# A transformer block on 8 cores: the own tokens' half is normed first, the u and q projections move between the two halves of the keys, and their ring slots are refilled ahead of the others

## The chip, the cores and the metric

The kernel runs on all eight cores of one Trainium2 chip. Each core runs the same program on its own data and writes its own 64 rows of the output; nothing is exchanged between the cores. The metric is the device time in microseconds of the slowest core, and lower is better. A run also has about 2 us outside the span from the first to the last instruction.

## The reference, cut to what matters

The block is a macaron transformer block over 512 tokens of width 1024, in float32:

```python
x = layer_norm(x, ln_in_g, ln_in_b)
h = x * (1.0 + mod(0, 1)) + mod(0, 0)
x = layer_norm(ALPHA * x + 0.5 * mod(0, 2) * swiglu(h, ffn1_w_in[l], ffn1_w_out[l]), ln1_g[l], ln1_b[l])
h = x * (1.0 + mod(1, 1)) + mod(1, 0)
y = token_mixer(h, w_mix_in[l], ...)
x = layer_norm(ALPHA * x + mod(1, 2) * y, ln2_g[l], ln2_b[l])
h = x * (1.0 + mod(2, 1)) + mod(2, 0)
x = layer_norm(ALPHA * x + 0.5 * mod(2, 2) * swiglu(h, ffn2_w_in[l], ffn2_w_out[l]), ln3_g[l], ln3_b[l])
```

The token mixer takes one projection of h, `z = h @ w_mix_in`, and splits it into: `u` (512 columns, into a causal mean pooling), `q` (512 columns), three pairs of keys and values (compressed, selected, window; 128 columns each), 24 columns of attention gates, and 2048 columns of branch gates. The compressed keys and values go through a small two-layer network with a GELU. Keys and values are needed for all 512 tokens; `u`, `q` and both sorts of gates are needed only for the tokens that a core writes.

## The kernel before, in words

**Who computes what.** Up to the keys and values every core works on all 512 tokens (first norm, first FFN, second norm, keys and values). The host rolls the tokens for each core, so that the core's own 64 tokens are always the last ones, 448 to 511, with the 16 tokens before them as the halo of the pooling. From there on a core works on its 64 own tokens alone: u, q, gates, attention, mixing, second FFN.

**Halves.** The end of the first FFN, the norm behind it and the keys run in two halves of 256 tokens, `part(0)` and `part(1)`, so that TensorE has the first half's keys to compute while VectorE, ScalarE and GpSimd norm the second half. The normed tile is `X`; `h_own` (L1619, L1620) is made from it for the 64 + 16 own and halo tokens, and `x_own` for the residual; both need the second half. The semaphore `own_made` tells that both are there.

**TensorE's order around the change.** It is written out by hand. `keys_and_values` (two halves of keys, 8 k-steps of 12 matmuls each, L602 to L604; then the values for four tiles of 128 tokens, L719 to L724); the compression matmuls (L835, 32 of them, into bank 0); the projections of u and q from ring tiles 0 to 7 (L847, and L819/L820 through `project`); 16 small matmuls for the attention gates (L854); the transposes of the compressed hidden row (L825, waits for `cmp_act`) and of q (`q_twice`); the second compression layer (L909, L913); the first scores (L873); and then attention mixed with the branch gates (L819/L820), the pooling product (L952), branches, mix-out, and FFN 2.

**The GELU chain.** When the compression matmuls are done, ScalarE squares (L1219), VectorE forms the argument (L1657, L1658), ScalarE loads a table and takes the tanh (L1221), VectorE multiplies (L1660, signals `cmp_act`), TensorE transposes, VectorE copies (L1667), and L909 can run.

**The ring.** All weights from w_mix_in's u and q columns on (111 tiles, mostly 128 x 1024, 512 KB) come through a ring of 32 slots. The slots are buffers whose first owner has finished: 8 slots of the first FFN's h (`SLOTS_H1`, tiles 0 to 7, loaded during the end of the first FFN), 2 of its activations, 4 in `X`, 6 in the split weights, 8 in the keys' h and 4 more weight slots. Tile i goes to slot i % 32. The sync engine's queue (SP) issues them in order; `ring_panel` (L469) waits for `ring_used >= i - 31` when a slot is used again, and TensorE raises `ring_used` by one with each tile that it has used. Ahead of certain tiles SP also waits for the first owners: `own_made` and `h_hi_done` ahead of tile 10, the low parts, `panels_used` for the keys and the splits ahead of tile 14, and the end of the values ahead of tile 20. Tile 8 is the first branch gate tile, 9 the pooling weight, 10 to 24 more branch gates, 25 to 32 the two branches, 33 to 40 mix-out, and 41 to 110 FFN 2.

Of the kernel before, what the change touches and what calls it, by code (L numbers as in the profile page):

```python
# [21 lines left out]
F32 = mybir.dt.float32  # L22
F32R = mybir.dt.float32r
ALU = mybir.AluOpType
# [4 lines left out]
P = 128  # L29
D = 1024  # L30
T = 512
# [38 lines left out]
S_EARLY, Q_EARLY = 7, 6  # L70
Q0 = 4
# [99 lines left out]

MORE_LOADS = {B_KV + i: 1 for i in range(GROUP)}
# [7 lines left out]
def part(h):  # L180
    return slice(HALF * h, HALF * h + HALF)

# [22 lines left out]
def build(nc, xT, cols, ada_w, ada1, ffn1_in, ffn1_out, kv_w, w1, w2, pos, ident_in,  # L205
          core_in, dist_in, ln_rows_in, mix_w, gate_w, pool_w, branch_a, branch_b, mixout_w, ffn2_in, ffn2_out, out):
    with ExitStack() as ctx:
# [38 lines left out]
        q_twice = at("q_twice", [P, HPG, 2, HEAD], B + 6144)  # L246
# [202 lines left out]
        def _(sp):  # L449
# [82 lines left out]
            for i in range(SLOTS_H1, N_RING):  # L532
                if i == SLOTS_H1 + SLOTS_ACT:

                    sp.wait_ge(own_made, 1)
                    sp.wait_ge(h_hi_done, 3 * KT)
                if i == SLOTS_H1 + SLOTS_ACT + SLOTS_X:
# [6 lines left out]
                if i == SLOTS_H1 + SLOTS_ACT + SLOTS_X + SLOTS_W:  # L544

                    sp.wait_ge(panels_used, N_PANELS)
# [11 lines left out]
        def _(gp):  # L558
# [12 lines left out]
            def low(h, m):  # L571
                gp.wait_ge(h_hi_done, KT * (h + 1) + m + 1)
                gp.tensor_tensor(k_lo[:, m, part(h)], hh[:, m, part(h)], k_hi[:, m, part(h)].bitcast(F32),
# [24 lines left out]
        def _(pe):  # L598
# [69 lines left out]
            def turned_sums(h):  # L668
                for i, added in enumerate((sum_half, q_half)):

                    pe.wait_ge(added, h + 1)
                    for t in range(2):
                        to = HALF * i + P * t
                        ins = pe.transpose(psum[:, SUM_BANK, to:to + P], scr[:, i, HALF * h + P * t:HALF * h + P * t + P],
                                           ident[:, :])
# [18 lines left out]
            def keys_and_values():  # L694

                for h in range(2):
                    for k in range(KT):
                        by, count = low_ready(h, k)
                        if by == "dve":
                            pe.wait_ge(h_low_dve, count)  # L700
                        else:
                            pe.wait_ge(h_low_pool, count)
                        if h == 0 and k % 2 == 0:
                            pe.wait_ge(split_done, B_KV + k // 2 + 1)
                        for m in range(GROUP):
                            ins = product(psum[:, GROUP_BANK[m], part(h)], k // 2, GROUP * (k % 2) + m,
                                          k_hi[:, k, part(h)], k_lo[:, k, part(h)], k == 0, k == KT - 1)
                        if h == 1 and k % 2 == 1:
                            ins.then_inc(panels_used, 1)
                        if h == 0:  # L710
                            beside(1, k)
# [3 lines left out]
                for t in range(TT):  # L715
                    o_ = psum[:, V_BANK[t // 2], 2 * P * (t % 2):2 * P * (t % 2) + 2 * P].rearrange("p (v c) -> p v c", v=2)
# [11 lines left out]
            def first_ffn():  # L728
# [46 lines left out]
                for h in range(2):  # L775
                    pe.wait_ge(z_done, LATE - 1 + h)
                    k = 0
                    for j, kn in enumerate(OUT_SPLIT):
# [3 lines left out]
                        for kk in range(kn):  # L782
                            ins = product(psum[:, 5 - h, part(h)], p % 4, kk, act_hi[:, k, part(h)],
                                          act_lo[:, k, part(h)], k == 0, k == FT - 1)
# [22 lines left out]
            keys_and_values()  # L807


            def landed(i):  # L810

                pair = range(i - i % 2, min(i - i % 2 + 2, N_RING))
                pe.wait_ge(ring_landed[i % RING // 2], 32 * (i // RING) + 16 * len(pair))
                return ring[i % RING]

            def project(i, tokens, b, first, last, width=D, col=0):

# [1122 lines left out]
```

## Time and profile before

| | |
|---|---|
| Median of 3 runs | 608.35 us (607.61 to 673.06) |
| Profiled execution, its own time | 608.16 us |
| Its span (core 0, the slowest) | 606.4 us |
| Spans of the 8 cores | 599.9 to 606.4 us |
| TensorE busy | 583.8 us (96%) |
| VectorE, ScalarE, GpSimd busy | 288.7, 178.1, 203.5 us |
| DMA queue of the weights | 139.63 MB, 69.8% of the engines' time |
| The chain that ended last | PE 86%, DMA 9%, DVE 2% |

Times are counted from the span's start. The profile calls TensorE PE (its weight loads PEld), VectorE DVE, ScalarE ACT, GpSimd POOL, and SyncE SP. "Idle before <- X" is how long an engine stood before an instruction, and what it then waited for. In the stretches, the numbers behind the limits are the busy microseconds of each engine (with the count of instructions), then the granted clock of TensorE as a share of full speed, the busy share of the 16 DMA engines, and GB/s.

### The profile page before, as it was taken

What the parts mean: (1) busy time and instruction counts of PE and PEld (TensorE: products, weight loads), DVE (VectorE), ACT (ScalarE), POOL (GpSimd) and SP (SyncE); (2) the same over time, 40 slices, a digit from 0 to 9 for tenths busy, and PEclk for the clock granted to TensorE, in tenths of its full rate; (3) what the DMA queues carried; (4) which work ended last, traced back from release to release, by engine and by line L of the source; (5) the groups of instructions that cost most, each with busy time, mean ns of one, the idle gap of its engine ahead of it and who ended that gap; (6) DMA issues with size and microseconds to landing.
All of it is one profiled execution on the core that took longest, in us unless ns stands there. A gap on an engine that the chain in (4) does not pass through costs nothing.

```text
span 606.4 us, 7874 instructions; the slowest of 8 cores (599.9 to 606.4 us)
## 1 busy us (share of the span) xinstructions
PE 583.8 (96%) x3150; PEld 436.7 (72%) x3150; DVE 288.7 (48%) x487; ACT 178.1 (29%) x266; POOL 203.5 (34%) x101
## 2 busy tenths in 40 slices
PE   7999998999999999999999999999999999999964
PEld 3777887888888888888888888899987644533311
DVE  2553598656556556556338461137950721321002
ACT  3443843232232232232222222216601422210010
POOL 0333446444444444444444454327730000000000
PEclk9799998899999999999999999999999999999998
DMA  8992767646546546556466677326799999999993
GB/s 226 341 322 74 242 203 216 206 157 216 179 166 215 176 167 216 175 173 201 165 201 198 205 281 252 93 73 206 269 302 328 366 326 327 339 327 321 339 330 128
DMA packets 49908, 140.21 MB, mean 231 GB/s; under 512 B 5328, under 2 KB 10320, under 8 KB 48464
## 3 DMA queue, kind: packets, MB, share of 16 engines
q1 hardware_dynamic: 49728, 139.63, 69.8%
q8 instruction: 25, 0.41, 0.3%
q10 hardware_dynamic: 144, 0.08, 0.1%
q14 instruction: 11, 0.09, 0.0%
HBM read 139.42 MB, written 0.26 MB: 230 GB/s over the span
## 4 chain that ended last, share of the span: by engine, by line
PE 86%; DMA 9%; DVE 2%; POOL 1%; ACT 1%; SPq 1%; issue 1%; DVEq 0%; ACTq 0%
PE psum L602 21%; PE psum L603 20%; PE psum L604 20%; PE psum L819 11%; DMA ring<-in_ffn_out 3%; DMA ring<-in_ffn_in 3%; PE psum L617 2%; DMA ada_first<-in_ada 2%; PE psum L630 1%; PE psum L847 1%; PE psum L893 1%; PE psum L835 1%; PE psum L825 1%; DMA ada_raw<-in_ada_w 1%; POOL w_lo L568 1%; DVE acc L1482 1%
## 5 line engine op out<-in xcount | busy, mean ns | idle before, releaser
L568 POOL TENSOR_TENSOR w_lo<-raw,w_hi 128x1024 fp32r<-128x1024 f32 x74 | 185.4, 2507 | 235.7 <-ACT w_hi L1051 235.5
L602 PE MATMUL psum<-h_hi,w_hi 128*128 128x512 f32 x352 | 139.5, 396 | 0.0
L603 PE MATMUL psum<-h_lo,w_hi 128*128 128x512 f32 x352 | 138.1, 392 | 0.0
L604 PE MATMUL psum<-h_hi,w_lo 128*128 128x512 f32 x352 | 138.0, 392 | 0.0
L1482 DVE SCALAR_TENSOR_TENSOR acc<-ada_raw,cact,acc 128x512 f32<-128x512 f32 x98 | 111.0, 1168 | 40.4 <-DMA ada_raw<-in_ada_w 40.2
L1051 ACT ACTIVATE w_hi<-raw 128x1024 fp32r<-128x1024 f32 x74 | 77.8, 1052 | 52.6 <-PE psum L604 45.2
L602 PEld LDWEIGHTS psum<-h_hi,w_hi 128*128 128x128 f32 x352 | 66.8, 190 | 16.1 <-issue 2.5
L604 PEld LDWEIGHTS psum<-h_hi,w_lo 128*128 128x128 f32 x352 | 66.6, 189 | 14.2
L603 PEld LDWEIGHTS psum<-h_lo,w_hi 128*128 128x128 f32 x352 | 66.7, 190 | 13.6
L602 PE MATMUL psum<-act_hi,w_hi 128*128 128x512 f32 (+1 forms) x198 | 72.9, 368 | 0.0
L604 PE MATMUL psum<-act_hi,w_lo 128*128 128x512 f32 (+1 forms) x198 | 72.4, 366 | 0.0
L603 PE MATMUL psum<-act_lo,w_hi 128*128 128x512 f32 (+1 forms) x198 | 72.4, 365 | 0.0
L1497 DVE SCALAR_TENSOR_TENSOR scr<-scr,psum 128x512 f32<-128x512 f32 x22 | 15.0, 684 | 58.5 <-ACT scr L1121 58.5
L604 PEld LDWEIGHTS psum<-act_hi,w_lo 128*128 128x128 f32 x198 | 37.3, 189 | 6.1
L603 PEld LDWEIGHTS psum<-act_lo,w_hi 128*128 128x128 f32 x198 | 37.4, 189 | 6.0
L602 PEld LDWEIGHTS psum<-act_hi,w_hi 128*128 128x128 f32 x198 | 37.4, 189 | 5.9
L819 PE MATMUL psum<-ring,h 128*64 128x512 f32 (+1 forms) x96 | 39.0, 559 | 2.1 <-DMA ring<-in_ffn_out 1.0
L1115 ACT ACTIVATE act_hi<-scr 128x512 fp32r<-128x512 f32 x21 | 13.3, 632 | 88.6 <-DVE scr L1502 88.6
L820 PE MATMUL psum<-ring,h 128*64 128x512 f32 (+1 forms) x96 | 39.0, 559 | 0.0
L819 PEld LDWEIGHTS psum<-ring,h 128*64 128x64 f32 x96 | 12.7, 137 | 26.0 <-issue 22.2
L1121 ACT ACTIVATE scr<-psum 128x512 f32<-128x512 f32 x22 | 13.1, 594 | 56.7 <-PE psum L604 56.7
L819 PE MATMUL psum<-ring,actT 128*64 128x512 f32 x44 | 20.7, 600 | 5.3 <-DMA ring<-in_ffn_out 5.3
(287 smaller groups left out, 728.2 us busy)
## 6 DMA issues: line engine op xcount, KB each, us to landing
ada_raw<-in_ada_w SPq DMA_DIRECT2D x112, 256.0 KB, 4.5
raw<-in_ffn_in SPq DMA_DIRECT2D x44, 512.0 KB, 4.0
ring<-in_ffn_in SPq DMA_DIRECT2D x32, 512.0 KB, 8.4
ring<-in_mix_w SPq DMA_DIRECT2D x24, 512.0 KB, 8.4
ring<-in_ffn_out SPq DMA_DIRECT2D x22, 512.0 KB, 17.0
ada_first<-in_ada SPq DMA_DIRECT2D x8, 1024.0 KB, 15.3
raw<-in_ffn_out SPq DMA_DIRECT2D x16, 448.0 KB, 3.6
ring<-in_ffn_in SPq DMA_DIRECT2D x16, 384.0 KB, 16.2
```

Source lines behind the costliest of these rows:

```text
L568: gp.tensor_tensor(w_lo[:, p % 4, :], raw[:, p % 2, :], w_hi[:, p % 4, :].bitcast(F32), ALU.subtract).then_inc(split_done, 1)
L602: pe.matmul(o_, w_hi[:, wslot, ws], xh, start=first, stop=False)
L603: pe.matmul(o_, w_hi[:, wslot, ws], xl, start=False, stop=False)
L604: return pe.matmul(o_, w_lo[:, wslot, ws], xh, start=False, stop=last)
L617: ins = pe.matmul(psum[:, 6, 2 * m:2 * m + 2], acc[:, n % ADA_SLOTS, m * P:(m + 1) * P], ones[:, 0:2], start=True, stop=True)
L819: pe.matmul(psum[0:OWN, b, 0:half], tokens, w[:, col:col + half], start=first, stop=last)
L820: return pe.matmul(psum[OWN:2 * OWN, b, 0:half], tokens, w[:, col + half:col + width], start=first, stop=last)
L1051: act.activation(w_hi[:, p % 4, :], raw[:, p % 2, :], ACT.Copy).then_inc(split_hi, 1)
L1115: act.activation(act_hi[:, c - 1, :], scr[:, (c - 1) % 2, :], ACT.Copy).then_inc(act_hi_done, 1)
L1121: act.activation(scr[:, c % 2, :], bank(b), ACT.Tanh, scale=0.5).then_inc(tanh_done, 1)
L1482: dve.scalar_tensor_tensor(a, ada_raw[:, b, :], sc, a, ALU.mult, ALU.add).then_inc(ada_used, 1)
L1497: dve.scalar_tensor_tensor(scr[:, c % 2, :], scr[:, c % 2, :], 1.0, bank(b), ALU.add, ALU.mult).then_inc(gated, 1)
```

## The change

Four things are changed together.

1. `tokens_of(h)` is `part(1 - h)`: the half with the own tokens is normed first and its keys are computed first.
2. VectorE makes `h_own` right after the first normed half; `own_made` now counts to 2 (`h_own`, then `x_own`).
3. TensorE computes u and q (`own_inputs`) between the two halves of the keys, in banks 7 and 6 in place of 3 and 2. `q_twice` is copied before the values reach bank 6, and lies in another place. The attention gates move from bank 7 to bank 3.
4. The ring's slots are taken in another order after tile 7: first 8 and 9, then 0 to 7 again, then 10 to 31. `freed_by` and `landed_count` give the waits that belong to it. The waits for first owners move with their slots, from tiles 10, 14 and 20 to tiles 18, 22 and 28.

```diff
+def ring_slot(i):
+
+    return i if i < SLOTS_H1 else RING_LAP[(i - SLOTS_H1) % RING]
...
+def tokens_of(h):
+
+    return part(1 - h)
...
-                if i >= RING:
-
-                    sp.wait_ge(ring_used, i - RING + 1)
-                sp.dma_start(ring[i % RING][:, 0:width], src).then_inc(ring_landed[i % RING // 2], 16)
+                need(sp, ring_used, freed_by(i) + 1)
+                sp.dma_start(ring[ring_slot(i)][:, 0:width], src).then_inc(ring_landed[ring_slot(i) // 2], 16)
...
-                if i == SLOTS_H1 + SLOTS_ACT:
-
-                    sp.wait_ge(own_made, 1)
+                if i == 2 * SLOTS_H1 + SLOTS_ACT:
+
+                    sp.wait_ge(own_made, 2)
                     sp.wait_ge(h_hi_done, 3 * KT)
...
+            def own_inputs():
+
+                pe.wait_ge(own_made, 1)
+                for k in range(KT):
+                    w = landed(R_UQ + k)
+                    for g in range(4):
+                        to = (HALO + OWN) * g
+                        pe.matmul(psum[:, U_BANK, to:to + HALO + OWN], w[:, g * P:(g + 1) * P], h_own[:, k, :],
+                                  start=(k == 0 and g == 0), stop=(k == KT - 1 and g == 3))
+                    for i in range(2):
+                        ins = pe.matmul(psum[OWN * i:OWN * i + OWN, Q_BANK, HALF:], h_own[:, k, HALO:],
+                                        w[:, 512 + 256 * i:768 + 256 * i], start=(k == 0), stop=(k == KT - 1))
+                    ins.then_inc(ring_used, 1)
...
-            keys_and_values()
+            keys(0)
+            own_inputs()
+            keys(1)
+            values()
...
+                dve.wait_ge(xhat_done, 2 * KT)
+                link(dve.tensor_tensor(h_own[:, :, :], X[:, :, OWN0 - HALO:T], over_tokens(mod[:, 0, :], HALO + OWN),
+                                       ALU.mult))
+                dve.tensor_tensor(h_own[:, :, :], h_own[:, :, :], over_tokens(mod[:, 1, :], HALO + OWN),
+                                  ALU.add).then_inc(own_made, 1)
                 normalize(1, 0)
```

The first place is TensorE between the compression matmuls and the first scores (scr is the compressed hidden row, w1v its weights). Before, its last rows are:

```order
L835 MATMUL psum<-w1v,blocks 64x256
L847 MATMUL psum<-h_own,ring_77 128x80 [waits ring_landed0,kv_taken,own_made]
L847 MATMUL psum<-h_own,ring_77 128x80 x3
...
L854 MATMUL psum<-gate_ws,h_own 64x12 [waits gate_ws_landed]
L854 MATMUL psum<-gate_ws,h_own 64x12 x15
L825 MATMUL psum<-ident,scr 128x128 [waits cmp_act]
L825 MATMUL psum<-ident,scr 128x128
L825 MATMUL psum<-ident,q_twice 128x128 [waits q_twice_made]
L825 MATMUL psum<-ident,q_twice 128x128 x3
L909 MATMUL psum<-hidden,w2s 64x31 [waits cmp_hidden_T]
```

In the same place of the changed program stands:

```order
L879 MATMUL psum<-w1v,blocks 64x256
L889 MATMUL psum<-gate_ws,h_own 64x12 [waits gate_ws_landed,kv_taken]
L889 MATMUL psum<-gate_ws,h_own 64x12 x15
L869 MATMUL psum<-ident,scr 128x128 [waits cmp_act]
L869 MATMUL psum<-ident,scr 128x128
L869 MATMUL psum<-ident,q_twice 128x128 x4
L943 MATMUL psum<-hidden,w2s 64x31 [waits cmp_hidden_T]
```

The 8 steps of u and q are gone from between the compression matmuls and the wait for `cmp_act`; the 16 gate matmuls are all that is left there.

The second place is the SP queue behind the attention gates' weights. The names ring_77 to ring_108 are slots 0 to 31. Before:

```order
L469 DMA ring_85<-in_mix_w 128x1024
L469 DMA ring_86<-in_pool_w 128x512
L469 DMA ring_87<-in_mix_w 128x1024 [waits h_hi_done,own_made]
L469 DMA ring_88<-in_mix_w 128x1024
L469 DMA ring_89<-in_mix_w 128x1024
L469 DMA ring_90<-in_mix_w 128x1024
L540 DMA dist<-in_dist 128x512 [waits h_low_pool]
L469 DMA ring_91<-in_mix_w 128x1024 [waits split_done,panels_used]
```

Now:

```order
L495 DMA ring_85<-in_mix_w 128x1024
L495 DMA ring_86<-in_pool_w 128x512
L495 DMA ring_77<-in_mix_w 128x1024 [waits ring_used]
L495 DMA ring_78<-in_mix_w 128x1024 [waits ring_used]
...
L495 DMA ring_84<-in_mix_w 128x1024 [waits ring_used]
L495 DMA ring_87<-in_mix_w 128x1024 [waits h_hi_done,own_made]
...
L566 DMA dist<-in_dist 128x512 [waits h_low_pool]
L495 DMA ring_91<-in_mix_w 128x1024 [waits split_done,panels_used]
```

Eight tiles that need only that TensorE has used a slot stand ahead of those that need the norm and the keys to be done. From tile 40 on the queue reads the same in both programs but for the slots' names: tile i waits until i - 31 tiles are used.

The third place is VectorE between the two normed halves. Before, `X` of one half is followed at once by that of the other:

```order
L1418 SCALAR_TENSOR_TENSOR st<-psum,st 128x2 [waits dve_chain]
L1425 TENSOR_TENSOR X<-X,psum 128x256 [waits rows_ready]
L1427 TENSOR_TENSOR X<-X,psum 128x256 [waits scaled]
L1425 TENSOR_TENSOR X<-X,psum 128x256 [waits rows_ready]
L1427 TENSOR_TENSOR X<-X,psum 128x256 [waits scaled]
```

Now:

```order
L1452 SCALAR_TENSOR_TENSOR st<-psum,st 128x2 [waits dve_chain]
L1459 TENSOR_TENSOR X<-X,psum 128x256 [waits rows_ready]
L1461 TENSOR_TENSOR X<-X,psum 128x256 [waits scaled]
L1498 TENSOR_TENSOR h_own<-X,mod 128x640 [waits xhat_done]
L1500 TENSOR_TENSOR h_own<-h_own,mod 128x640 [waits dve_chain]
L1459 TENSOR_TENSOR X<-X,psum 128x256 [waits rows_ready]
L1461 TENSOR_TENSOR X<-X,psum 128x256 [waits scaled]
```

The two h_own instructions have come in between.

## Rows read from the trace of the kernel before

**Rows 1.** Chain that ended last, core 0, its longest piece: start, us, what
```profile
577.35 18.16 DMA ring<-in_ffn_out
```

**Rows 2.** Timeline of the SP queue, core 0: start, length of the issuing, what
```profile
423.03 0.74 SPq L469 DMA_DIRECT2D ring<-in_pool_w  x1
435.64 2.22 SPq L469 DMA_DIRECT2D ring<-in_mix_w  x4
...
440.31 13.03 SPq L469 DMA_DIRECT2D ring<-in_mix_w  x11
...
485.46 33.35 SPq L469 DMA_DIRECT2D ring<-in_ffn_in  x25
```

**Rows 3.** Stretches of core 0: busy us by engine, clock, DMA share, GB/s
```profile
434.00:436.00 2.00, 2.00 (x19) 2.00 (x19) 1.97 (x3) 1.06 (x1) 2.00 (x2) 1.00 0.13 48
436.00:438.00 2.00, 2.00 (x19) 2.00 (x18) 2.00 (x2) 0.00 (x0) 2.00 (x2) 1.00 0.42 31
438.00:440.00 2.00, 2.00 (x19) 2.00 (x18) 2.00 (x1) 1.09 (x2) 2.00 (x1) 1.00 0.92 283
485.40:524.40 39.00, 38.43 (x215) 16.89 (x216) 7.01 (x20) 9.44 (x19) 0.00 (x0) 1.00 0.99 328
```

**Rows 4.** Timeline of PE, core 0, at the borders of its stages: start, length
```profile
426.51 0.39 PE L602 MATMUL psum<-k_hi,w_hi 128*128 128x256 f32 x1
...
438.26 0.28 PE L719 MATMUL psum<-w_hi,k_hi 128*128 128x256 f32 x1
...
450.07 0.43 PE L835 MATMUL psum<-w1k,blocks 128*64 128x256 f32 x1
...
457.13 1.12 PE L847 MATMUL psum<-h_own,ring 128*128 128x80 f32 x8
...
470.07 1.06 PE L854 MATMUL psum<-gate_ws,h_own 128*64 128x12 f32 x32
471.06 0.44 PE L825 MATMUL psum<-ident,scr 128*128 128x128 f32 x2
```

**Rows 5.** Timeline of ACT, core 0: start of the GELU chain
```profile
457.24 0.38 ACT L1219 ACTIVATE scr<-psum 128x256 f32<-128x256 f32 x1 [6.47 <-PE psum L835]
457.64 1.28 ACT L1221 ACT_TABLE_LOAD   x1
458.94 0.42 ACT L1221 ACTIVATE scr<-scr 128x256 f32<-128x256 f32 x1
```

**Rows 6.** Timeline of DVE, core 0: last multiply of the GELU chain
```profile
459.39 0.42 DVE L1660 SCALAR_TENSOR_TENSOR scr<-scr,psum 128x256 f32<-128x256 f32 x1 [0.98 <-ACT scr L1221]
```

**Rows 7.** Timeline of DVE, core 0: second half's first norm step, and h_own
```profile
423.69 0.42 DVE L1425 TENSOR_TENSOR X<-X,psum 128x256 f32<-128x256 f32 x1 [2.01 <-PE psum L684]
...
431.21 0.82 DVE L1619 TENSOR_TENSOR h_own<-X,mod 128x640 f32<-128x640 f32 x1
432.06 1.24 DVE L1620 TENSOR_TENSOR h_own<-h_own,mod 128x640 f32<-128x640 f32 x1
```

**Rows 8.** Ring tile 10, core 0: its issue, and us from it to landing
```profile
L469 SPq DMA_DIRECT2D ring<-in_mix_w x1: 328/328/328, 435.6 to 435.6; - x1
...
DMA to landing us min/median/max: 4.8/4.8/4.8
```

**Rows 9.** Ring tile 49 (FFN 2), core 0: its issue, and us to landing
```profile
L469 SPq DMA_DIRECT2D ring<-in_ffn_in x1: 328/328/328, 498.4 to 498.4; - x1
...
DMA to landing us min/median/max: 5.4/5.4/5.4
```

**Rows 10.** Ring tile 41, core 1: its issue, and us to landing
```profile
L469 SPq DMA_DIRECT2D ring<-in_ffn_in x1: 328/328/328, 478.9 to 478.9; - x1
...
DMA to landing us min/median/max: 4.1/4.1/4.1
```

**Rows 11.** An early stall of PE, core 0: timeline of PE
```profile
101.59 2.62 PE L617 MATMUL psum<-ones,acc 128*128 128x2 f32 x16 [1.57 <-DVE acc L1482]
```

**Rows 12.** A stretch behind that stall, core 0, columns as in rows 3
```profile
102.00:104.00 2.00, 2.00 (x14) 2.00 (x13) 2.00 (x3) 0.00 (x0) 2.00 (x1) 0.65 0.94 323
```

More of the change, by code:

```diff
@@ L170, with freed_by, landed_count @@
 RING_EARLY = {14 + i: i for i in range(SLOTS_H1)}
+RING_LAP = ([SLOTS_H1 + i for i in range(SLOTS_ACT)] + list(range(SLOTS_H1))
+            + list(range(SLOTS_H1 + SLOTS_ACT, RING)))
+def ring_slot(i):
+    return i if i < SLOTS_H1 else RING_LAP[(i - SLOTS_H1) % RING]
+def freed_by(i):
+    return max((j for j in range(max(i - RING, 0), i) if ring_slot(j) == ring_slot(i)), default=-1)
+def landed_count(i):
+    last = min(i - i % 2 + 1, N_RING - 1)
+    return 16 * sum(ring_slot(j) // 2 == ring_slot(i) // 2 for j in range(last + 1))
 MORE_LOADS = {B_KV + i: 1 for i in range(GROUP)}
@@ L692, in beside, with landed @@
                     rows(h)
[L694 to L711, printed above, removed]
+            def landed(i):
+                pe.wait_ge(ring_landed[ring_slot(i) // 2], landed_count(i))
+                return ring[ring_slot(i)]
@@ new lines, in project, with keys @@
+            def project(i, tokens, b, first, last, width=D, col=0):
+                w, half = landed(i), width // 2
+                pe.matmul(psum[0:OWN, b, 0:half], tokens, w[:, col:col + half], start=first, stop=last)
+                return pe.matmul(psum[OWN:2 * OWN, b, 0:half], tokens, w[:, col + half:col + width], start=first, stop=last)
+            def keys(h):
+                for k in range(KT):
+                    by, count = low_ready(h, k)
+                    if by == "dve":
+                        pe.wait_ge(h_low_dve, count)
+                    else:
+                        pe.wait_ge(h_low_pool, count)
+                    if h == 0 and k % 2 == 0:
+                        pe.wait_ge(split_done, B_KV + k // 2 + 1)
+                    for m in range(GROUP):
+                        ins = product(psum[:, GROUP_BANK[m], tokens_of(h)], k // 2, GROUP * (k % 2) + m,
+                                      k_hi[:, k, tokens_of(h)], k_lo[:, k, tokens_of(h)], k == 0, k == KT - 1)
+                    if h == 1 and k % 2 == 1:
+                        ins.then_inc(panels_used, 1)
+                    if h == 0:
+                        beside(1, k)
@@ L806, in _ @@
             first_ffn()
-            keys_and_values()
[L810 to L816, printed above, removed]
-                w, half = landed(i), width // 2
-                pe.matmul(psum[0:OWN, b, 0:half], tokens, w[:, col:col + half], start=first, stop=last)
-                return pe.matmul(psum[OWN:2 * OWN, b, 0:half], tokens, w[:, col + half:col + width], start=first, stop=last)
+            keys(0)
+            own_inputs()
+            keys(1)
+            values()
             def turn_rows(b, src):
```

83 lines of the change are left out of this document (39 added, 44 removed).

## The prediction, made before the changed kernel was run

> **What bounds the kernel now.** I read the chain that ended last first, from its end. Core 0 sets the time. Its chain ends in a transfer of FFN 2 weights that TensorE waits for, from 577.35 to 595.5 us [rows 1]. So the end of the kernel is the end of the weight stream, and a microsecond counts only if it moves the last tile.
>
> The SP queue and the stretches show what moves it. After the pooling weight at 423.03 SP waits for the normed second half and goes on at 435.64 [rows 2]. What was queued ran out meanwhile: three stretches of 2 us moved at 48, 31 and 283 GB/s [rows 3], where the stage behind moves 328. The hole costs 6 - (48 + 31 + 283) x 2 / 328 = 3.8 us. This is what the new order fills.
>
> But from 485 us on the stream has a second limit. SP issues 25 FFN 2 tiles one by one over 33 us [rows 2], each when TensorE has used the tile 31 places earlier; TensorE is busy 38.43 of 39 us of that stage [rows 3]. How close this is shows in the landings. Into empty DMA engines a tile takes 4.8 us on core 0 [rows 8] and 4.1 us on core 1 [rows 10]. Tile 49, issued at 498.4 in the middle of the stage, took 5.4 us [rows 9]. It had 0.6 us of queue ahead of it by the first, 1.3 us by the second. The stream is thus nearly empty there, and waits for slots: an earlier stream does not help, and a later TensorE hurts by what goes beyond 0.6 to 1.3 us. So the question is what the change does to TensorE by 485 us.
>
> **The change, part by part.**
>
> *Token order.* Swapping the halves changes no shape and no count: 0.
>
> *h_own on VectorE.* Two instructions, 0.82 + 1.24 = 2.06 us [rows 7]. VectorE stands idle for 2.01 us ahead of the second half's first step, waiting for TensorE's rows [rows 7]; the two fit there, and that step starts about 0.1 us late. Without this cover it would be 2 us, and even that would cost nothing: the second half's keys now start 13 us later. Behind the norm the two instructions are gone, which releases the tiles behind `x_own` sooner, but SP is not there yet.
>
> *u and q on TensorE.* 8 steps, 470.07 - 457.13 = 12.94 us [rows 4], moved with the same shapes to behind the first half's keys, where 426.51 was the second half's start [rows 4]. `h_own` is there at about 423.8, so no wait. The second half's keys (438.26 - 426.51 = 11.75), the values (11.81) and the compression matmuls (7.06) follow [rows 4], all 12.94 later. Nothing they wait for becomes later: the second half's low parts get 13 us of slack; the last two weight splits wait for `panels_used` in the first steps of the second half and move with it, still ahead of the values. TensorE is back in step at the end of compression, at 457.13 + 12.94 = 470.07: 0 so far.
>
> *The GELU chain.* This is the term that counts. It starts at 457.24 with ScalarE's square, goes through a table load of 1.28 us, and ends with VectorE's multiply at 459.39 + 0.42 = 459.81 [rows 5, 6]. Counted from TensorE's border at 457.13 it takes 2.68 us. Before, u and q hid it with 12.94 us of matmuls. Now only the 16 gate matmuls lie beside it: 471.06 - 470.07 = 0.99 us [rows 4]. With about 0.1 us for TensorE to start again (my estimate), it stands idle 2.68 + 0.1 - 0.99 = 1.8 us. The q transposes no longer wait for `q_twice`, but they stand behind this wait on TensorE's queue, and so do L909, the scores, and everything up to the first branch gate tile. The q copy was beside the gate matmuls, so nothing is given back. Bounds: 1.6 us without the restart and with VectorE freed of the copy a little sooner; 2.1 us if the restart costs 0.4.
>
> The table load is where the Trainium skill speaks against the change. What the row shows: the load takes 1.28 us and the tanh starts at 458.94, 1.30 us after the load's start [rows 5]. The page "ScalarE: Activation LUTs", section "What ACT_TABLE_LOAD costs", puts a drain of about 1380 ns on top, some 2.66 us for every switch of set. By the row the sum stays as above; by the page the exposed chain would be 1.38 us longer, 3.2 us, and the time 1.4 us higher. I go by the row.
>
> *The new slot order.* Tiles 10 to 17 now wait for one used step each. TensorE is at u and q from 426.4 and takes 12.94 / 8 = 1.62 us a step, so they are issued from about 428.0 to 439.4. A tile of 512 KB takes 1.6 us at 328 GB/s [rows 3], and the old queue lasts to 434.2, so there is no hole: tile 17 lands at 434.2 + 8 x 1.6 = 447.0, and tiles 18 to 21 and the distance table at 454.2. Tiles 22 to 27 now wait for the second half's keys, 438.26 + 12.94 = 451.2: in time, and they last to 463.8. Tiles 28 to 39 wait for the values, 450.07 + 12.94 = 463.0. From SP's issue at 435.64 until data moved again it took about 2.4 us [rows 2, 3], so here is a new, smaller hole of about 1.6 us. Of the 3.8 us some 2.2 remain won at tile 39.
>
> *Where the two meet.* Tile 40 on wait for slots. Tile 41 was issued at 485.46 [rows 2] when the pooling product had used its tile; it is now issued 1.8 us later, and the stream, 2.2 us ahead, has run empty by then. What was won is spent waiting. From there each tile lands late by 1.8 us less the queue that tile 49, the tightest that I looked up, had ahead of it: 1.8 - 0.6 = 1.2 us by core 0's own empty landing, 1.8 - 1.3 = 0.5 by core 1's, 1.8 if that queue was no slack at all. Behind this stage the stream runs at the engines' rate, and nothing changes the shift before the last tile.
>
> **Sum.** Span 606.4 + 1.2 = 607.6 us. The profiled execution took 608.16 us for a span of 606.4, so 609.4 for it; the median of the runs shown is 608.35, and 608.35 + 1.2 = 609.55. I predict 609.5 us, with 608.8 to 610.2 from the bounds of this case.
>
> **Rivals.**
>
> *The filled hole carries through (faster).* If the slack for slots is larger than I read, because landings stretch when eight cores load at once, the stream stays ahead and TensorE's 1.8 us disappear in its wait at the end. For it: the transfer piece at the end is 18 us long [rows 1], and cores that stream slower than core 0 have more queue. Against it: 5.4 us for tile 49. It decides once tiles 41 to 54 have more than 1.8 us of queue. It gives 608.35 - 2.2 = 606.2, and at the most -3.8 = 604.6.
>
> *No net effect.* The queue ahead of the slot-bound tiles is just about TensorE's shift. 608.3 us.
>
> *The clock falls in the new gap (slower).* At 101.59 us TensorE had stood idle for 1.57 us and then did 16 matmuls of two columns [rows 11]; the granted clock of the next 2 us was 0.65, the mean of the levels of 2.4 and 1.2 GHz over the stretch [rows 12]. The new gap is as long, 1.8 us, and stands between small matmuls too: gates of 12 columns ahead, 31 and 64 columns behind, and more waits until the first scores. Against it: transposes of 128 columns come soon, and the waits of 1 us in this place take no clock now. If it falls, a few microseconds of the attention stage run at half speed: a fall over 5 us that are half filled costs about 2.5 us, all before tile 41's slot is free. 609.5 + 2.5 = 612.0 us. It decides from any fall between 471 and 485 us on core 0.
>
> *Something moved comes late.* VectorE builds the compression blocks beside GpSimd's distance products now, and the values' bank waits for the q copy. Both have over 4 us of slack by my count. If one missed, TensorE loses 1 to 3 us: 610.5 to 612.5.
>
> **How the numbers follow.** My forecast 0.52; clock 0.17; hole carries through 0.12; no net effect 0.13; something late 0.06. The range of 606.0 to 613.0 takes in all but the far ends of the first and the last rivals. A change of 2% is 12.2 us, about what a measurement of this kernel can tell from no change: none of the cases comes near it. Faster 0.01, same 0.96, slower 0.03, the last for several clock falls together.
>
> **What would show it.** Right: TensorE idle for about 1.8 us ahead of the first transpose behind the gate matmuls, released by VectorE's multiply; no hole in the stream around 435 us, one of 1 to 3 us around 463; tile 41 issued near 487.3 us, landing in 4 to 5 us; the chain still ending in FFN 2 transfers. Wrong: landings of tiles 41 to 54 of 6 us and more with the end not later; a wait at the second half's keys or at the values; granted clock under 1.00 between 471 and 485 us; or the u and q steps taking other than 1.62 us each.

## The result, and the profile after

The changed kernel takes 611.92 us (median of 20 runs, 607.72 to 648.31); the kernel before, beside it, 608.11 us (20 runs). The ratio is 1.0043, with a 95% interval from 1.0023 to 1.0063: 0.0043 x 608.11 = 2.6 us slower (1.4 to 3.8), within 2%. A few runs of either are disturbed and far above the rest; the ratios leave them out.

The profiled execution took 609.84 us; its slowest core is core 6, with a span of 608.0 us. Where the forecast spoke of core 0 I show core 0. First its SP queue, to be read beside [rows 2] (start, length of the issuing, what):

```profile
421.26 14.31 SPq L495 DMA_DIRECT2D ring<-in_mix_w  x12
435.62 0.53 SPq L566 DMA_DIRECT2D dist<-in_dist  x1
444.37 1.69 SPq L495 DMA_DIRECT2D ring<-in_mix_w  x3
...
485.30 33.35 SPq L495 DMA_DIRECT2D ring<-in_ffn_in  x25
```

SP no longer waits at 435. Twelve tiles go out between 421.26 and 435.57, as TensorE works through u and q. The stretches of core 0 show what that did to the stream (busy us by engine, clock, DMA share, GB/s; the first and the last answer to [rows 3]):

```profile
434.00:436.00 2.00, 2.00 (x19) 2.00 (x18) 0.43 (x5) 0.20 (x1) 0.00 (x0) 1.00 1.00 342
...
464.00:466.00 2.00, 0.42 (x4) 0.43 (x5) 0.55 (x2) 1.13 (x3) 0.00 (x0) 1.00 1.02 311
466.00:468.00 2.00, 1.92 (x21) 1.54 (x18) 1.02 (x4) 0.76 (x2) 0.00 (x0) 0.59 1.01 336
468.00:472.00 4.00, 2.94 (x15) 1.64 (x14) 2.62 (x13) 0.94 (x3) 0.00 (x0) 0.50 0.93 304
472.00:478.00 6.00, 6.00 (x23) 3.83 (x24) 2.16 (x9) 2.35 (x7) 0.00 (x0) 0.50 0.90 313
478.00:485.00 7.00, 7.00 (x43) 4.30 (x42) 4.40 (x18) 3.17 (x8) 0.00 (x0) 0.86 0.29 99
...
485.40:524.40 39.00, 38.43 (x216) 16.93 (x214) 6.92 (x21) 9.43 (x18) 0.00 (x0) 1.00 0.96 307
```

The hole at 434 to 440 is gone: 342 GB/s in place of 48. But at 466 the granted clock falls to its lower level of 1.2 GHz (0.50), and from 478 to 485 the stream carries 99 GB/s: it has run out of slots and stands until TensorE reaches the pooling product. Ahead of the fall, in the stretch from 464, TensorE was busy for 0.42 of 2 us. Its timeline on core 0 shows why (beside [rows 4]):

```profile
462.74 1.06 PE L889 MATMUL psum<-gate_ws,h_own 128*64 128x12 f32 x32
465.58 0.44 PE L869 MATMUL psum<-ident,scr 128*128 128x128 f32 x2 [1.78 <-DVE scr L1704]
465.85 0.60 PE L869 MATMUL psum<-ident,q_twice 128*128 128x128 f32 x4
...
484.26 1.00 PE L986 MATMUL psum<-means,ring 128*128 128x64 f32 x8
```

It waits 1.78 us for VectorE's multiply at the end of the GELU chain. ScalarE's part of that chain on the same core (beside [rows 5]):

```profile
463.36 1.28 ACT L1255 ACT_TABLE_LOAD   x1
464.65 0.42 ACT L1255 ACTIVATE scr<-scr 128x256 f32<-128x256 f32 x1
```

All cores have this gap, and seven of the eight fall in clock behind it, for very different times. The stretch from 462 to 486 us, cores 0 to 7 in order:

```profile
462.00:486.00 24.00, 21.09 (x143) 13.62 (x141) 12.04 (x48) 9.51 (x22) 0.31 (x1) 0.72 0.71 238
462.00:486.00 24.00, 21.03 (x163) 13.40 (x161) 12.19 (x49) 10.81 (x25) 0.31 (x1) 0.93 0.87 280
462.00:486.00 24.00, 20.75 (x163) 13.32 (x161) 12.18 (x49) 10.80 (x25) 0.31 (x1) 0.93 0.86 271
462.00:486.00 24.00, 21.02 (x179) 13.44 (x177) 12.19 (x49) 10.80 (x25) 0.31 (x1) 1.00 0.91 301
462.00:486.00 24.00, 21.02 (x167) 13.53 (x164) 12.18 (x49) 10.80 (x25) 0.31 (x1) 0.93 0.87 278
462.00:486.00 24.00, 21.09 (x164) 13.27 (x161) 12.19 (x49) 10.22 (x24) 0.31 (x1) 0.86 0.83 270
462.00:486.00 24.00, 21.08 (x131) 13.52 (x127) 11.34 (x46) 8.71 (x20) 0.31 (x1) 0.64 0.74 246
462.00:486.00 24.00, 20.83 (x163) 13.47 (x161) 12.18 (x49) 10.81 (x25) 0.31 (x1) 0.93 0.86 276
```

Read the clock, third number from the end. A mean of 0.64 over 24 us is (1 - 0.64) x 2 x 24 = 17 us at the lower level on core 6; 0.93 is 3.4 us, 0.72 on core 0 is 13 us, and core 3 has none. In the kernel before this stretch reads 1.00 on all eight cores; its core 0:

```profile
462.00:486.00 24.00, 22.80 (x195) 16.00 (x195) 11.30 (x47) 7.42 (x19) 0.00 (x0) 1.00 1.00 356
```

What the fall costs up to the pooling product, core 3 without and core 6 with the long fall:

```profile
466.93 0.44 PE L869 MATMUL psum<-ident,scr 128*128 128x128 f32 x2 [1.78 <-DVE scr L1704]
...
480.29 1.00 PE L986 MATMUL psum<-means,ring 128*128 128x64 f32 x8
```

```profile
465.45 0.44 PE L869 MATMUL psum<-ident,scr 128*128 128x128 f32 x2 [1.78 <-DVE scr L1704]
...
485.92 1.00 PE L986 MATMUL psum<-means,ring 128*128 128x64 f32 x8
```

That is 13.36 us on core 3 and 20.47 us on core 6: the long fall costs 7.1 us. The metric is the slowest of eight cores, so it takes the longest fall of a run. That would explain why the times of the changed kernel spread from 607.7 to 614.4 us; only one of these runs left a trace, so it is not shown for the others. The chain of waits still ends in the FFN 2 weights, on core 6 with this piece, which answers to [rows 1]:

```profile
578.56 18.68 DMA ring<-in_ffn_out
```

### The profile page after: what moved, and what is told of

Read it like the earlier page. It is cut to its first block, busy times and chain, and to the rows that moved or that the text cites. A ratio compares the mean times of both kernels' runs of the same rounds, so it can differ in the third digit from the quotient of the medians.

```text
span 608.0 us, 7876 instructions; the slowest of 8 cores (603.7 to 608.0 us)
## 1 busy us (share of the span) xinstructions
PE 585.1 (96%) x3150; PEld 436.6 (72%) x3150; DVE 291.6 (48%) x487; ACT 178.4 (29%) x266; POOL 203.7 (34%) x101
## 4 chain that ended last, share of the span: by engine, by line
PE 89%; DMA 7%; DVE 2%; ACT 1%; POOL 1%; issue 0%; DVEq 0%; SPq 0%; ACTq 0%
PE psum L628 21%; PE psum L630 21%; PE psum L629 21%; PE psum L727 10%; DMA ring<-in_ffn_out 3%; DMA ring<-in_ffn_in 2%; PE psum L643 2%; PE psum L927 2%; PE psum L755 1%; PE psum L869 1%; PE psum L879 1%; PE psum L656 1%; PE psum L907 1%; DMA colv<-in_cols 1%; PE psum L675 1%; PE psum L758 1%
## 5 line engine op out<-in xcount | busy, mean ns | idle before, releaser
L1521 DVE SCALAR_TENSOR_TENSOR acc<-ada_raw,cact,acc 128x512 f32<-128x512 f32 x98 | 120.9, 1271 | 31.8 <-DMA ada_raw<-in_ada_w 31.6
L629 PEld LDWEIGHTS psum<-h_lo,w_hi 128*128 128x128 f32 x352 | 66.1, 188 | 13.4
```

The costliest lines, as they stand in the source:

```text
L629: pe.matmul(o_, w_hi[:, wslot, ws], xl, start=False, stop=False)
L1521: dve.scalar_tensor_tensor(a, ada_raw[:, b, :], sc, a, ALU.mult, ALU.add).then_inc(ada_used, 1)
```

## The experiments

Three explanations stood against each other for the 2.6 us: TensorE's 1.8 us of lateness passed on by slots (my forecast), the clock fall in the gap, and a new slot order worth less than it should be. The kernel before, beside the runs of the first four experiments, had a median of 609.24 us; beside the later ones 609.65 and 609.63 us.

**1. The gap filled.** Seven matmuls of 128 columns whose result nobody uses stand in the wait. TensorE is as late as in the changed kernel, but not idle.

```diff
             ins.then_inc(gates_summed, 1)
+            for _ in range(7):
+                pe.matmul(bank(2, P), ones[:, :], ident[:, :], start=True, stop=True)
             pe.wait_ge(cmp_act, 1)
```

> The changed kernel with 7 idle-time matmuls (ones times identity, 128 columns, into the free bank 2) between the 16 gate matmuls and the wait for the GELU chain; they compute nothing that is used. The gap in useful work stays 1.8 us, but TensorE is busy in it. My theory (the gap costs 1.8 us by itself and the rest comes from the half clock that it sets off on 7 of 8 cores, for 3.4 to 17 us): granted clock 1.00 between 462 and 486 us on nearly all cores, the pooling product (L952 in the kernel before) about 13.4 us behind the first transpose as before the change and not 18.7 as in core 0's profile; time +0.5 to +1.5 us against the kernel before. Rival A (the new hole in the weight stream near 455 us and the late tiles 28 to 39 cost the time): clock restored, time unchanged against the changed kernel, +2.6 us. Rival B (the gap alone costs all): +2.6 us as well, but with no wait for transfers ahead of 575 us.

Measured: 608.20 us, ratio 0.9988 (0.9973 to 1.0003). TensorE's timeline on core 5 of this kernel, and two of its stretches:

```profile
463.25 1.06 PE L889 MATMUL psum<-gate_ws,h_own 128*64 128x12 f32 x32
464.24 1.83 PE L893 MATMUL psum<-ident,ones 128*128 128x128 f32 x14
466.08 0.44 PE L869 MATMUL psum<-ident,scr 128*128 128x128 f32 x2
```

```profile
462.00:486.00 24.00, 22.79 (x189) 14.71 (x185) 12.18 (x49) 10.81 (x25) 0.31 (x1) 1.00 0.95 301
470.00:500.00 30.00, 29.16 (x175) 16.26 (x177) 11.53 (x46) 11.67 (x27) 0.00 (x0) 1.00 0.95 297
```

The second stretch in the changed kernel, on its core 6:

```profile
470.00:500.00 30.00, 28.94 (x141) 16.47 (x141) 11.83 (x47) 10.73 (x25) 0.00 (x0) 0.76 0.69 229
```

The transposes start as late behind the gates as before, 2.83 us, and the clock is 1.00 from 462 to 486 us on all eight cores. Filling the wait takes back 0.0043 + 0.0012 = 0.0055 of the ratio, 3.3 us. The stream shows the same amount: from 470 to 500 us its share is 0.935 in the mean of the eight cores, where the changed kernel has 0.836, and (0.935 - 0.836) x 30 = 3.0 us. So the loss is the clock's, and the 1.8 us of lateness and the fuller stream together cost nothing that the interval can tell.

**2. The old slot order in the changed kernel.** Tile i goes to slot i % 32 again and the first owners' waits stand where they were; u and q stay between the halves.

```diff
 def ring_slot(i):
-    return i if i < SLOTS_H1 else RING_LAP[(i - SLOTS_H1) % RING]
+    return i % RING
...
-                if i == 2 * SLOTS_H1 + SLOTS_ACT:
+                if i == SLOTS_H1 + SLOTS_ACT:
```

> The changed kernel with the slot order of before (tile i in slot i % 32, the waits for first owners back at tiles 10, 14 and 20); halves, h_own and the early u and q stay. My theory (from tile 41 on the stream waits for slots, so what it won before is lost there): the same time as the changed kernel within 0.7 us, about +2.6 us against before, the same gap and the same clock falls. Rival A (the new order's hole near 455 us costs): 1 to 3 us faster than the changed kernel. Rival C (the new order gains what it fills near 435 us and hides part of the loss): 1 to 3 us slower than the changed kernel, +4 to +5 us.

Measured: 618.59 us, ratio 1.0157 (1.0126 to 1.0188), 9.6 us over the kernel before and about 7 us over the changed one. I had expected the slot order to be worth nothing, and that fell. The SP queue of core 0 and a stretch of it:

```profile
426.39 2.03 SPq L495 DMA_DIRECT2D ring<-in_mix_w  x4
428.47 0.62 SPq L566 DMA_DIRECT2D dist<-in_dist  x1
444.38 13.90 SPq L495 DMA_DIRECT2D ring<-in_mix_w  x11
```

```profile
434.00:444.00 10.00, 10.00 (x86) 10.00 (x85) 0.44 (x5) 2.12 (x2) 6.50 (x4) 1.00 0.28 88
```

Tile 14's slot belongs to the keys' weights. It comes free at the end of the second half's keys, and the 12.94 us of u and q now lie ahead of that: SP issues the four tiles ahead of it and stands for 15 us, and the DMA share is 0.28 where the changed kernel has 1.00. From 420 to 470 us the share is 0.71 to 0.81 by core, 0.764 in the mean of eight, against 0.946 in the kernel before: (0.946 - 0.764) x 50 = 9.1 us of stream lost, and 9.6 us are measured. The new slot order does not fill a small old hole; it keeps the early u and q from digging a large one. I had judged the two parts of the change by themselves, and they only work together.

**3. A shorter chain.** The tanh table is asked for ahead of the last copy of the values, and the q transposes go ahead of the wait.

```diff
             ins.then_inc(gates_summed, 1)
+            turn_rows(5, q_twice[:, :, :, :].rearrange("p j r d -> p (j r d)")).then_inc(q_turned, 1)
             pe.wait_ge(cmp_act, 1)
             turn_rows(1, scr[:, 0, 0:256]).then_inc(cmp_turned, 1)
-            turn_rows(5, q_twice[:, :, :, :].rearrange("p j r d -> p (j r d)")).then_inc(q_turned, 1)
...
+                    act.preload_act_table(ACT.Tanh)
```

> The changed kernel with two covers put back: ScalarE loads the tanh table ahead of the last values copy (1.28 us out of the GELU chain), and the four q transposes (0.6 us) go ahead of TensorE's wait for the chain. My theory: the chain takes 1.4 us from TensorE's border and 0.99 + 0.45 us of matmuls lie beside it, so the gap shrinks from 1.78 us to under 0.2 us, no clock fall, TensorE back in step with the kernel before; time within 0.7 us of before (-0.7 to +0.5), so about 2.5 us faster than the changed kernel. Rival A (the stream's new hole costs): still +1.5 to +2.6 us. Rival C (the filled hole is worth 2 us or more once TensorE is in step): -2 to -4 us.

Measured: 611.42 us (606.88 to 614.12), ratio 1.0026 (1.0002 to 1.0050). That is 1.0 us less than the changed kernel loses, which the intervals do not tell from nothing, where I had expected some 2.5. The gap is split in two, as core 6 shows:

```profile
464.99 0.66 PE L869 MATMUL psum<-ident,q_twice 128*128 128x128 f32 x4
466.35 0.44 PE L869 MATMUL psum<-ident,scr 128*128 128x128 f32 x2 [0.70 <-DVE scr L1704]
467.30 0.43 PE L942 MATMUL psum<-hidden,w2s 128*64 128x31 f32 x8 [0.52 <-DVE hidden L1707]
```

In the profiled execution three cores of eight fall, 3 to 7 us each. It is the fastest of the twelve; others reach 614 us, as high as the changed kernel, which falls of this size would not explain. These runs left only each core's span and mean clock. In seven of the twelve the slowest core has a mean clock of 0.976 to 0.979, as core 6 of the changed kernel has with its long fall (0.977). So in this profile the shorter gaps set off fewer falls, but the long ones seem to be there still.

**4. The old kernel with its chain exposed.** u and q stand ahead of the compression matmuls in the kernel before, so that they no longer hide the GELU chain; ring, halves and banks are as before.

```diff
+            pe.wait_ge(own_made, 1)
+            pe.wait_ge(kv_taken, 2)
+            for k in range(KT):
+                w = landed(R_UQ + k)
+                ...
+                project(R_UQ + k, h_own[:, k, HALO:], 2, k == 0, k == KT - 1, 512, 512).then_inc(ring_used, 1)
             pe.wait_ge(w1_landed, 32)
             pe.wait_ge(kv_blocks, 8)
```

> The kernel before with one change: the u and q steps stand ahead of the compression matmuls instead of behind them, so the GELU chain loses its cover, while halves, h_own, the place of the values and the slot order are untouched. My theory: the same gap of 1.8 us and the same clock falls as the changed kernel, +2 to +3.5 us against before. Rival A or any theory that puts the loss on the slot order or on the split of the keys: 0, or at most the bare 1 us of the gap.

Measured: 613.93 us, ratio 1.0080 (1.0063 to 1.0096), 4.9 us. Core 4, the slowest, has the same gap and the longest fall of all, (1 - 0.62) x 2 x 24 = 18 us within this stretch:

```profile
468.02 0.69 PE L825 MATMUL psum<-ident,scr 128*128 128x128 f32 x2 [1.78 <-DVE scr L1662]
```

```profile
462.00:486.00 24.00, 21.16 (x136) 14.06 (x133) 10.87 (x45) 7.70 (x19) 0.31 (x1) 0.62 0.95 319
```

Neither the token order nor the ring is needed for the loss. It is larger here than in the changed kernel, 4.9 against 2.6 us. That fits a fuller stream which hides a part of it there, but it was not tested by itself.

**5. Chain shorter and gaps filled.** Experiment 3 with three unused matmuls ahead of the transposes and two behind them.

```diff
             turn_rows(5, q_twice[:, :, :, :].rearrange("p j r d -> p (j r d)")).then_inc(q_turned, 1)
+            for _ in range(3):
+                pe.matmul(bank(2, P), ones[:, :], ident[:, :], start=True, stop=True)
             pe.wait_ge(cmp_act, 1)
             turn_rows(1, scr[:, 0, 0:256]).then_inc(cmp_turned, 1)
+            for _ in range(2):
+                pe.matmul(bank(2, P), ones[:, :], ident[:, :], start=True, stop=True)
```

> The earlier variant with the q transposes ahead of the wait for the GELU result and the tanh table asked for earlier, plus matmuls of 128 columns whose result is not used in the two waits it has left: three ahead of the first transpose of the GELU result (0.70 us idle there) and two behind it (0.52 us idle). Theory A (idle time between small matmuls makes the granted clock fall there, and the length of the fall differs from core to core and run to run, so that the slowest of 8 cores pays for the longest one): no half clock between 462 and 480 us on any core, the spread of the times (606.9 to 614.1 without the filling) shrinks to some 607 to 610, and the ratio to the kernel before is 0.997 to 0.999, TensorE being 0.5 us earlier than in the variant with the one gap filled (0.9988). Theory B (the spread and the loss of that variant come from the half clock of some 65 us that its profile shows in FFN 2): the filling changes nothing, ratio near 1.003 and times up to 614.

Measured: 607.89 us (606.47 to 609.94), ratio 0.9975 (0.9961 to 0.9989). It beats both kernels, by 1.5 us over the one before. No core falls from 462 to 486 us, and the spread is 3.5 us where experiment 3 had 7.2. Four of its cores run FFN 2 at a granted clock of 0.81, as all eight do in experiment 3's profile (it is 0.81 there and not the half clock of the expectation), and its time is good all the same; so that stretch was not experiment 3's loss.

**6. Later still, but never idle.** The filling of experiment 1 with 19 matmuls, 12 more.

```diff
-            for _ in range(7):
+            for _ in range(19):
```

> The changed kernel with 19 instead of 7 matmuls of 128 columns in the gap ahead of the GELU result, whose result is not used: at 1.83 / 7 = 0.26 us each TensorE is 12 x 0.26 = 3.1 us later than with 7, and never idle there. Theory A (the stream of FFN 2 tiles waits for slots, so that from here a later TensorE moves the end one for one): 608.2 + 3.1 = 611.3 us, ratio 1.004, with no clock fall in the attention stage; tile 41 issued at about 483 and landing 3 to 4 us later. Theory B (the queue in front of the DMA engines takes up a few us of lateness): ratio 0.999 to 1.001. The first prediction's own step counts all but 0.6 to 1.3 us of a lateness, which here has been used by the first 1.8 us: ratio 1.004.

Measured: 611.82 us, ratio 1.0031 (1.0010 to 1.0052). Against experiment 1 that is (1.0031 - 0.9988) x 609.65 = 2.6 us for 2.7 us of added lateness, as on core 0 the filling lasts 4.51 us where that of experiment 1 took 1.83. The two intervals together allow 1.0 to 4.2 us. So once the stream is ahead of its slots, most of a lateness of TensorE counts, and it may count one for one.

```profile
463.54 4.51 PE L893 MATMUL psum<-ident,ones 128*128 128x128 f32 x38
```

**7. The kernel before, late.** Twelve unused matmuls in the same place of the kernel before, to measure the term of my sum by itself.

```diff
             ins.then_inc(gates_summed, 1)
+            for _ in range(12):
+                pe.matmul(bank(1, P), ones[:, :], ident[:, :], start=True, stop=True)
             pe.wait_ge(cmp_act, 1)
```

> The kernel before with 12 matmuls of 128 columns whose result is not used, between the gate matmuls and the first transpose behind them: TensorE 12 x 0.26 = 3.1 us later from there on, never idle, stream and slot order as before. This measures alone the step by which I costed the change: each tile from 41 on lands late by the shift less 0.6 to 1.3 us of queue. By that step the end moves 1.8 to 2.5 us, ratio 1.003 to 1.004. If the stream is the limit on the slowest core (it has not yet run empty there), under 1 us, ratio 0.999 to 1.002. If every microsecond counts, 3.1 us, ratio 1.005.

Measured: 610.28 us, ratio 1.0012 (0.9997 to 1.0027): 0.7 us (-0.2 to 1.6), less than the 1.8 to 2.5 by my step. The transposes start 467.38 - 463.61 = 3.77 us behind the gates, where [rows 4] had 0.99: 2.8 us later, of which 2.1 us vanish. Stretches of core 3 in the kernel before, without the added matmuls, show where (the second line):

```profile
420.00:470.00 50.00, 48.80 (x425) 40.86 (x423) 27.10 (x67) 14.80 (x29) 18.22 (x14) 1.00 0.95 299
470.00:500.00 30.00, 30.00 (x179) 16.53 (x181) 11.13 (x43) 10.80 (x25) 0.00 (x0) 1.00 1.00 342
```

Here the share is 1.00 through the stage that I had called slot-bound. Three of the eight cores are like this (three more at 0.98 to 0.99), and their stream does not stand for a slot. The mean of the eight cores is 0.976 in the kernel before and 0.949 in this experiment, (0.976 - 0.949) x 30 = 0.8 us of stream, beside the 0.7 measured.

**8. Scores ahead of the compressed tokens.** On top of experiment 5, the first score products and VectorE's first two shifts go ahead of the compressed tokens' products and copies, in place of the two unused matmuls.

```diff
+            score(0)
             pe.wait_ge(cmp_hidden_T, 1)
...
             ins.then_inc(cmp_kv, 1)
-            score(0)
+            turn(0)
+            score(1)
...
```

> The variant with the q transposes first and the gap filled, and in addition real work in the place of the exposed chain: the first two score products go ahead of the products of the compressed tokens, VectorE's first two shifts ahead of its copies of them, and the first probability transpose and the second pair of scores ahead of the compressed scores. In the profile of that variant the first shift starts at 469.47 us on core 3 although its scores could be there at about 467.8; so the softmax chain starts 1.2 to 1.6 us earlier. Theory A (the stream is ahead of its slots, so that TensorE's place at the pooling product is worth one for one): tile 41 issued 1 to 1.5 us earlier than 480, ratio 0.9975 less 0.002 = 0.9955, at the least 0.997 if the work moved behind takes part of it back. Theory B (no slack left in the stream; it becomes the limit): ratio stays at 0.9975. No half clock between 462 and 480 us by either.

Measured: 608.55 us, ratio 0.9974 (0.9960 to 0.9988), the same as experiment 5; the 0.9955 that I had expected did not come. On core 3 the first shift starts 1.5 us nearer to the gate matmuls than there, but the pooling product only 0.6 us (480.21 - 465.13 = 15.08 us, against 479.68 - 463.97 = 15.71). What was gained ahead of the first probabilities is mostly given back before the pooling product: about 0.35 us by the compressed tokens' scores, which now stand behind the second scores, and about 0.3 at a wait for ScalarE's copy of the transposed probabilities, which core 3 of experiment 5 does not have:

```profile
475.85 1.10 PE L928 MATMUL psum<-V,PT 128*128 128x64 f32 x8 [0.26 <-ACT PT L1278]
```


**9. The changed kernel once more**, beside experiment 8 on one chip.

> The changed kernel as it is, run beside the others on this chip, so that the gap's price can be read within one chip. If the clock that falls in the gap is what it loses, its ratio to the kernel before is again 1.003 to 1.006, its times spread over several us (607.7 to 614.4 before), and a half clock of 3.4 to 20 us stands at about 466 us on most cores. If the loss belonged to the chip of the first comparison, the ratio is 0.999 to 1.002.

Measured: 612.64 us, ratio 1.0054 (1.0038 to 1.0069). Experiments 3 and 4, which lose time with the same falls, ran on another chip, so the loss is not one chip's. This time all eight cores fall, three of them for 13 to 17 us, and these three have the longest spans, 609.0 to 610.8 us, where the other five have 602.2 to 605.1. Core 5, the slowest:

```profile
468.35 0.44 PE L869 MATMUL psum<-ident,scr 128*128 128x128 f32 x2 [1.78 <-DVE scr L1704]
```

```profile
470.00:484.00 14.00, 12.93 (x52) 7.78 (x50) 7.90 (x36) 4.77 (x13) 0.00 (x0) 0.50 0.77 266
```

## Why the prediction was right and where it was wrong

The forecast was 609.5 us, 1.2 over the kernel before, with a range up to 613.0. Measured are 611.9 us, and 2.6 over by the ratio, which on the forecast's base gives 608.35 x 1.0043 = 611.0. That is in the range and slower by little, as forecast, but by a rival's mechanism and not by that of the main case. Where the main sum comes near, it does so by luck.

**u and q moved at no cost on TensorE: right.** Its eight steps run from 419.6 to 432.6 us on core 0, 1.62 us each as forecast, and there is no new wait at the second half's keys, at the values or at the compression.

**The exposed GELU chain: right, to the number.** 1.8 us was forecast and 1.78 us stands in the row. This is also where the table load was weighed: the load starts 0.02 us behind the square and takes 1.28 us again, and the tanh starts 1.29 us after the load's start. The Trainium skill, page "ScalarE: Activation LUTs", section "What ACT_TABLE_LOAD costs", adds a drain of about 1380 ns; by it the gap would have been an estimated 3.2 us. By that rule, the trace disagrees: no such time lies ahead of the load or between load and tanh here.

**The stream: the old hole gone: right; the new one at 463 us: wrong.** Tile 28 was issued at 455.9, at the end of the values, and landed in 5.5 us. With 4.8 us for an empty landing [rows 8] it had 0.7 us of queue ahead of it, near the 0.8 of the forecast, and the share stays at 1.00 from 440 to 456 us and at 0.97 from 456 to 463. Too long were the 2.4 us that I had taken from issue to moving data. Tile 41, issued into empty engines at 485.30, shows 1.0 us:

```profile
485.80:486.30 0.50, 0.50 (x6) 0.16 (x4) 0.50 (x2) 0.00 (x0) 0.00 (x0) 1.00 0.00 0
486.30:486.80 0.50, 0.50 (x4) 0.00 (x0) 0.03 (x2) 0.43 (x1) 0.00 (x0) 1.00 0.48 49
```

The emptiness came only at 478 to 485 us, where tile 41 waits for its slot. That it was issued at 485.30, near the forecast's 487.3, is an accident. I had counted from core 0 of the kernel before, which an early stall and clock fall had made late [rows 11, 12]. This profile has none there, so the first transpose comes at 465.58 instead of 472.86, 7.3 us earlier; and from it to the pooling product it takes 484.26 - 465.58 = 18.7 us instead of core 3's 13.4, 5.3 us more. Tile 41 landed in 6.6 us, not in 4 to 5, and tile 49 in 5.6.

**"1.8 - 0.6 = 1.2 us": the term that was mis-sized.** I took the slack of the slot-bound stage from two landings, of a core that was itself late. Experiment 7 measures it: of 2.8 us of lateness 2.1 us disappear (1.2 to 3.0 by its interval), and on most cores the stream, not the slots, is the limit there. Experiment 1 is the change without its clock fall, and it is at 0.9988 (0.9973 to 1.0003). Its profile shows both sides in the mean of eight cores. From 420 to 470 us the share rises from 0.946 to 0.998, 2.6 us of stream won, near the 2.2 of the forecast; from 470 to 500 it falls from 0.976 to 0.935, and 1.2 us are given back. So the waiting costs what I had said, but I had written off all that was won, as if the kernel before stood for slots in this stage; it loses only (1 - 0.976) x 30 = 0.7 us there. The case that I called "no net effect", or a small part of "the filled hole carries through", is what the main mechanism is worth.

**"The clock falls in the new gap": the rival that happened, given 0.17.** The evidence was on the page: a stall of 1.57 us between small matmuls at 101.59, and the clock at 0.65 behind it [rows 11, 12]. I discounted it because waits of 1 us in the attention stage take no clock in the kernel before. Those stand between larger pieces of work, where the new wait stands behind 16 x 2 matmuls of 12 columns; that this makes the difference was not tested by itself. Experiment 3 shows that even 0.70 and 0.52 us in this place are enough on three cores of eight. Its price was also mis-sized: I took a fall of 5 us costing 2.5. Falls last from 3 to over 18 us and cost up to 7.1 us on one core, and in both profiles of this kernel the slowest core is one with a long fall. That 612.0 us was written for this rival and 611.9 measured is partly luck. By the ratio it is 611.0, the main case's 1.2 us in the 612.0 are not there, and the fall costs 3.3 us, not 2.5.

**"Of the 3.8 us some 2.2 remain won": a wrong way to count.** Experiment 2 shows the new slot order to be worth 7 us under the new token order. The comparison that I made, new order against the old hole, leaves out what the moved u and q alone would have done to the waits for first owners.

Whether the length of a fall is chance or follows from something in the run stays open: core 6 has 17 us in the first profile of the changed kernel and 3.4 in that of experiment 9, core 3 none in the first and 17 in the second, from the same gap.

## What to carry to other kernels

Ask of every wait that a move exposes not only how long it is but what stands around it: a microsecond of idle TensorE among small matmuls can cost several at the lower clock, and a few unused matmuls in the wait take that back at no price as long as they end before the wait does (experiment 1, and 6 for what more of them cost). A slack that is read from one core's landings holds for that core; look at the share of the DMA engines in the same stage on all cores first. And where a change moves work past a resource's owner (here the keys' weights and their slots), cost the parts together, since one of them alone may be much worse than either end.

## What the runs showed of the hardware

- A gap of 1.78 us behind matmuls of 12 columns lowered the granted clock on seven of eight cores in one profile of the changed kernel and on all eight in the other; two gaps of 0.70 and 0.52 us did on three of eight. With the gap filled no core fell between 462 and 486 us, in four kernels (experiments 1, 5, 6 and 8). The page "TensorE: Matmul & The Clock Gate" of the Trainium skill, section "Part 1: The HAM clock gate", says that the throttled state is the default and activity releases it. By that rule, the trace agrees where the gap is filled; but on core 0 of the changed kernel the clock is still at its lower level from 472 to 478 us, with TensorE busy for 6.00 of 6 us.
- The early fall of [rows 11, 12] is in either kernel, on some cores. In the profiles of the kernel before and of experiments 5, 6, 7 and 8, which have no fall in the attention stage, the slowest core is each time one with this early fall, as core 2 of experiment 6, with a span of 610.3 us where the others have 605.4 to 608.5:

```profile
100.00:110.00 10.00, 9.90 (x38) 8.32 (x39) 8.31 (x9) 1.84 (x3) 5.34 (x2) 0.66 0.70 212
```

  So a part of the time of both kernels seems to hang on a stall that the change does not touch. Experiment 1's profile has none, and no experiment filled it.
- In experiments 1 and 5, among others, some cores run nearly all of FFN 2 at a granted clock of 0.81. Core 0 of experiment 1, and half a microsecond out of the same stretch:

```profile
530.00:590.00 60.00, 60.00 (x249) 20.25 (x247) 4.49 (x8) 4.65 (x7) 0.00 (x0) 0.81 1.00 328
550.00:550.50 0.50, 0.50 (x4) 0.22 (x4) 0.00 (x0) 0.28 (x1) 0.00 (x0) 0.81 0.67 254
```

  and core 3, which does not:

```profile
530.00:590.00 60.00, 52.39 (x257) 17.56 (x253) 3.85 (x6) 4.65 (x7) 0.00 (x0) 1.00 1.00 328
```

  This is not the fall of the attention stage, where short stretches read 0.50. Here every stretch of 4 us from 534 to 590 us reads 0.81, and so does each half microsecond from 550 to 556, so it is no mixture of 0.50 and 1.00. The matmuls of 512 columns start 0.53 us apart, where core 3 has 0.43. In experiment 1 it is cores 0, 1, 4 and 5, in experiment 5 cores 4 to 7, in experiment 8 cores 2 and 3; what chooses them was not followed. TensorE is busy for all 60 us, against 52.39 us at the full clock: it has taken up its whole slack, and the stream moves 328 GB/s either way. The spans differ by 1.1 us in the mean: 605.0, 603.5, 604.6 and 606.0 us for the four cores with it, 605.6, 602.8, 602.1 and 604.2 for the four without. Under a stream that is the limit a slower TensorE costs little here, while the fall to 0.50 under the attention stage costs up to 7 us.
